# 128 bytes in front of the shared tensors of a two-layer trunk, and the last tile's root on ScalarE

## The chip, the cores and the metric

The kernel runs on one core of a Trainium2 chip. The metric is the device time of one execution in microseconds (us); the median of the runs before the change is 1285.44 us. Engines are named as in the profile: PE (TensorE, with PEld for its weight loads), DVE (VectorE), ACT (ScalarE), POOL (GpSimd) and SP (SyncE, here a queue of DMAs).

## The reference

Two decoder layers over 512 rows of 1024 numbers, all in f32. `mod` comes from a conditioning vector.

```python
for l in range(2):
    h = x * (1 + sc1) + sh1
    y = hybrid_mixer(h, ...)          # one input projection; window attention and top-k attention; w_o
    x = layer_norm(ALPHA * x + (1 + gt1) * y, ln1_g[l], ln1_b[l])
    h = x * (1 + sc2) + sh2
    y = (silu(h @ w_gate) * (h @ w_up)) @ w_down      # D_FF = 2816 = 22 chunks of 128
    x = layer_norm(ALPHA * x + (1 + gt2) * y, ln2_g[l], ln2_b[l])
return x
```

`layer_norm` is `(x - mean) * (var + 1e-5) ** -0.5 * g + b`.

## The kernel before

**Split products.** Every large product is made of three: each operand is kept as a rounded high half and the low rest (`w_hi`, `w_lo`; `hT_hi`, `hT_lo`; `gu_hi`, `gu_lo`), and PE runs high x high, high x low, low x high into one bank (`split_product`, L627 to L631; `fresh_piece`, L685 to L698, does the same in another order for a piece whose low half may come late). In each of these one operand is loaded as weights (128 x 128, the stationary one, a PEld row) and the other streams past it (up to 512 columns, the moving one). In a row of the profile the moving operand is named first: `bank<-w_hi,gu_hi` streams `w_hi` past `gu_hi`.

**Stages of a layer.** Input projection (five chunks of columns) with index scores and top-k between them; attention over 64 heads-by-tiles (scores, softmax, transposes of the probabilities into `pT`, values by `pT` against `v_a` or `v_b`); the output projection in two halves of columns (phases WO0, WO1); then the feed-forward part in two groups g of 12 and 10 chunks: `gate_up` (stationary w, moving hT, result to `gu_hi` and `gu_lo`) and `down` (stationary gu, moving w) in two halves, phases DN00, DN01, DN10, DN11. Weights come in pieces of 128 x 1024 through a ring of four slots; ACT makes `w_hi`, DVE makes `w_lo`.

**The order at the end.** The last phase, DN11 of layer 1, is finished tile by tile (`finish_tile`, 4 tiles of 128 rows). Per tile DVE then runs `residual` (L1793, L1796, L1801), `moments` (L1807, L1808, which asks for the root by the semaphore `rs_asked`), and `output_tile`: two halves of (x - mean) * g (L1823), a wait for them, a wait on `rs_done`, two halves of x * root + b (L1830), each of which lets SP send 256 KB out. POOL makes the root, a power of -1/2 on 128 x 1 numbers (`rsqrt`, L476).

**Where tensors lie.** SBUF tensors are allocated one behind the other, each rounded up to 32 bytes per partition. Two groups share one region after `exp_first`: the tensors of attention (L167 to L179) and those of the feed-forward part (L196 to L200). In the compiled kernel before they start at these bytes of a partition:

```
tensor            start     remainder by 512
w_raw, w_hi, w_lo 16512, 32896, 49280    128
xs, hT_hi, hT_lo  65664, 82048, 98432    128
ada_w, ada_acc, g_row, ident, ones, band 128 (each)
pq, pk            162304, 178688           0
v_b, v_a          182784, 185856           0
wi (128 bytes)    188928                   0
qT, kiT, kT       189056, 205440, 207488 128
scores, pT        215680, 220288         128
gu_hi, gu_lo      162304, 186880           0
silu_g, gu, ztmp  211456, 215552, 219648   0
```

A block of 128 columns is 512 bytes, so every stationary block of a tensor and every 512-column moving piece of one has the remainder of its tensor.

Of the kernel before, what the change touches and what calls it, by code (L numbers as in the profile page):

```python
# [11 lines left out]
ACT = mybir.ActivationFunctionType  # L12

P = 128
D_MODEL, SEQ, DEPTH = 1024, 512, 2
# [10 lines left out]
T = SEQ // P  # L26
# [90 lines left out]
def build_trunk(nc, x, c_col, positions, inv_freq, weights, w_ada, b_ada, b_gate, ln_col, ln_row, sinks, g_col, out):  # L117
    with ExitStack() as ctx:
        def sb(name, shape, dt=F32, on=ctx):
            return on.enter_context(nc.sbuf_tensor(name, shape, dt))  # L120

        def sem(name):
            return ctx.enter_context(nc.semaphore(name))
# [16 lines left out]
        ident = sb("ident", [P, P])  # L140
# [13 lines left out]
        rs_in = sb("rs_in", [P, 32])  # L154
        rs_out = sb("rs_out", [P, 32])
# [5 lines left out]
        recip = sb("recip", [P, 2, HEADS])  # L161
        top8 = sb("top8", [P, T, 8])
        exp_first = sb("exp_first", [P, 1])


        with ExitStack() as att:
# [82 lines left out]
        av_done = sem("av_done")  # L249
        rs_asked = sem("rs_asked")  # L250
        rs_done = sem("rs_done")
        y_ready = sem("y_ready")
        y_transposed = sem("y_transposed")
        yT_hi = sem("yT_hi")
# [90 lines left out]
        def at_roped(l, c, t):  # L345
            return (12 * l if c % 2 == 0 else 8 * l) + 4 * (c // 2) + t + 1
# [10 lines left out]
        def rs_index(l, r):  # L357
            return 16 * l + r
# [100 lines left out]
        def _(pool):  # L459
# [12 lines left out]
            def rsqrt(l, r):  # L472
                n = rs_index(l, r)

                pool.wait_ge(rs_asked, n + 1)
                nc.gpsimd.tensor_tensor(rs_out[:, n:n + 1], rs_in[:, n:n + 1], minus_half[:], ALU.pow)\  # L476
                    .then_inc(rs_done, 1)
# [81 lines left out]
            for l in range(DEPTH):  # L559
                if l == 0:  # L560
                    ada_fetch(2 * KD + 4 + RING)
                    pool.wait_ge(tables_ready, 1)
                if l == 0:
                    ada_fetch(3 * KD + 4)
                else:
                    for t in range(T):
                        rope(l, 0, t)
                pool.wait_ge(roped, at_roped(l, 0, T - 1))
                for g in range(KV_HEADS):
                    other = slice((1 - g) * HD, (2 - g) * HD)  # L570
                    nc.gpsimd.memset(kT[other, :, g, :], 0.0).then_inc(keys_zeroed, 1)
                    pool.wait_ge(keys_zeroed, 2 * l + g + 1)
                if l == 0:
                    pool.wait_ge(small_in, 16 * 4)
                if l == 0:
                    ada_fetch(ASIDE_FROM + RING)
                for t in range(T):
                    rope(l, 2, t)
                for t in range(T):
                    rope_keys(l, t)  # L580
                for i in range(64 + LAG_ROOT):
                    if i in ASIDE_AT and l == 0:
                        ada_fetch(ASIDE_FROM + RING + ASIDE_AT.index(i) + 1)
                    if i in ROPE_AT:
                        rope(l, 4, ROPE_AT.index(i))
                    if i == ROPE_AT[-1]:
                        pool.wait_ge(roped, at_roped(l, 4, T - 1))
                        pool.dma_start(scratch[:], b_gate[2 * l].to_broadcast([P, D_MODEL])).then_inc(gate_in[0], 16)
                    if (i - LAG_ROOT) % 8 == 7 and i > LAG_ROOT:
                        rsqrt(l, (i - LAG_ROOT) // 8)  # L590
                    if i in AFFINE_AT and l > 0:
                        affine(2 * l, AFFINE_AT.index(i))
                    if i in GAIN_AT:
                        gain(l, GAIN_AT.index(i))
                    if i in WO_AT:
                        gained_low_half(l, WO_AT.index(i))
                if l == 0:
                    ada_fetch(5 * KD + RING)
                ln_rows(2 * l + 1)
                for t in range(T):  # L600
                    rsqrt(l, 8 + t)
                if l == 0:
                    base = 5 * KD + RING
                    with pool.Fori(0, FG[0] // 2) as i:
                        for j in range(KD):

                            pool.wait_ge(ada_used, i * KD + (base + j - RING + 1))
                            pool.dma_start(ada_w[:, j % RING, :], w_ada[i + (base + j) // KD, (base + j) % KD])\
                                .then_inc(ada_in[j % RING], 16)
                    fetched[0] = base + KD * FG[0] // 2  # L610
                    ada_fetch(6 * DEPTH * KD)
                ln_rows(2 * l + 2)
                for t in range(T):
                    rsqrt(l, 12 + t)


# [648 lines left out]
        def _(act):  # L1265
# [197 lines left out]
            for l in range(DEPTH):  # L1463
                for c in range(2):
                    if c == 1:
                        convert(l, C0P[2] + 2)
                    for t in range(T):
                        if (l, c) != (0, 0):
                            evacuate(l, c, t)
                        if c == 0 and t == 1:  # L1470
                            convert(l, C0P[1] + 2)
                    convert(l, C0P[c + 1] + 3 + c)
                for t in range(T):
                    copy_q(l, 0, t)
                convert(l, C0P[3] + 1)
                copy_keys(l, 1)
                for n in range(6):
                    for h in range(4):
                        relu(l, n // 2, 4 * (n % 2) + h)
                    if n == 0:  # L1480
                        convert(l, C0P[3] + 2)
                    elif n <= T:
                        evacuate(l, 2, n - 1)
                convert(l, C0P[4] + 3)
                for t in range(T):
                    evacuate(l, 3, t)
                for t in range(T):
                    copy_q(l, 2, t)
                convert(l, C0P[4] + 4)
                nc.scalar.activation(exp_first[:], ident[:, 0:1], ACT.Exp)  # L1490
                copy_keys(l, 3)
                attention(l)
                for t in range(T):
                    convert(l, WO_P + 4 + t + 1)
                for t in range(2):
                    build_h(2 * l + 1, t, 0, 0)
                convert(l, GU_P[0] + 3)
                for t in range(2, T):
                    build_h(2 * l + 1, t, 0, GU_P[0] + 4)
                feed(l, 0)  # L1500

                act.wait_ge(h_lo, at_tile(2 * l + 1, T - 1))
                act.wait_ge(h_hi, at_tile(2 * l + 1, T - 1))
                act.dma_start(scratch[:], b_gate[2 * l + 1].to_broadcast([P, D_MODEL])).then_inc(gate_in[1], 16)
                convert(l, GU_P[1] + 4)
                feed(l, 1)
                convert(l, NP)
                if l + 1 < DEPTH:
                    for t in range(2):
                        build_h(2 * l + 2, t, 4, 0)  # L1510
                    convert(l + 1, 3)
                    for t in range(2, T):
                        build_h(2 * l + 2, t, 4, 4)

# [2 lines left out]
        def _(dve):  # L1519
# [4 lines left out]
            def step(ins):  # L1524

                steps[0] += 1
                ins.then_inc(dve_step, 1)
                dve.wait_ge(dve_step, steps[0])
# [288 lines left out]
            def output_tile(t):  # L1817

                r = rs_index(DEPTH - 1, 12 + t)
                dve.wait_ge(row_in, 32 * 2 * DEPTH)  # L1820
                for half in range(2):
                    cols = slice(half * HALF, (half + 1) * HALF)
                    m = nc.vector.scalar_tensor_tensor(out=xs[:, t, cols], in0=xs[:, t, cols],  # L1823
                                                       scalar=mean_var[:, t, 0:1], in1=g_row[:, cols],
                                                       op0=ALU.subtract, op1=ALU.mult)
                step(m)
                dve.wait_ge(rs_done, r + 1)
                for half in range(2):
                    cols = slice(half * HALF, (half + 1) * HALF)
                    nc.vector.scalar_tensor_tensor(out=xs[:, t, cols], in0=xs[:, t, cols],  # L1830
                                                   scalar=rs_out[:, r:r + 1], in1=b_row[:, cols],
                                                   op0=ALU.mult, op1=ALU.add).then_inc(out_ready, 1)
# [357 lines left out]
```

## Time and profile before

| | us |
|---|---|
| median of 3 runs (1285.26 to 1285.64) | 1285.44 |
| the profiled execution | 1285.4 |
| its span, first to last instruction | 1283.7 |
| PE busy | 1240.9 |
| DVE, ACT, POOL busy | 801.4, 508.6, 274.9 |

The profiled execution lies at the median; 1.7 us of it lie outside the span. A row of the timeline gives start and duration of an instruction in us from the span's start; because matmuls are pipelined, their durations overlap, and the pace of PE is the distance from one start to the next. A row of groups gives a line, its operands, the count, the total busy time, the mean duration of one in ns, and the engine's idle time before them.

### The profile page before, as it was taken

How to read it: one execution, taken by the hardware profiler on the slowest of the kernel's cores; microseconds unless marked ns; L12 is line 12 of the kernel's file. 1: busy time of each engine (PE TensorE's matmuls, PEld its weight loads, DVE VectorE, ACT ScalarE, POOL GpSimd, SP SyncE). 2: the span in 40 equal slices, each digit the busy share in tenths (PEclk: the TensorE clock that was granted, in tenths of full speed). 3: DMA queues.
4: the chain of work that ended last, by engine and by line, in shares of the span. 5: the costliest groups of instructions: out<-in, count | busy, mean ns of one | idle time of the engine just before them, and what ended most of it. 6: DMA issues, size and time to landing. Idle time of an engine off the chain costs nothing. (4 is left out here: it accounts for less than half of the span.)

```text
span 1283.7 us, 18344 instructions
## 1 busy us (share of the span) xinstructions
PE 1240.9 (97%) x6394; PEld 1031.5 (80%) x6394; DVE 801.4 (62%) x1399; ACT 508.6 (40%) x1024; POOL 274.9 (21%) x282
## 2 busy tenths in 40 slices
PE   5999989999999999999999999999999999999996
PEld 5778877889888788888888788788988878888885
DVE  6888997776776764333776699756733364433337
ACT  4555568354333112222144566852633321222210
POOL 4027237501111010000007466670000000000001
PEclk9999999999999999999999999999999999999999
DMA  9672011434788554232423210121332234222311
GB/s 357 242 273 81 33 50 54 149 113 157 271 276 273 171 178 149 98 98 98 165 98 99 66 66 1 51 67 66 99 112 90 95 104 140 92 93 95 98 50 66
DMA packets 44850, 158.30 MB, mean 123 GB/s; under 512 B 5872, under 2 KB 5872, under 8 KB 44784
## 3 DMA queue, kind: packets, MB, share of 16 engines
q1 hardware_dynamic: 30528, 109.07, 24.8%
q0 software_dynamic: 12960, 47.19, 10.9%
q10 hardware_dynamic: 1296, 1.17, 0.3%
q8 instruction: 40, 0.66, 0.2%
q14 instruction: 26, 0.21, 0.1%
HBM read 155.31 MB, written 2.10 MB: 123 GB/s over the span
## 5 line engine op out<-in xcount | busy, mean ns | idle before, releaser
L629 PE MATMUL bank<-hT_hi,w_hi 128*128 128x512 f32 x640 | 249.7, 390 | 0.0
L630 PE MATMUL bank<-hT_lo,w_hi 128*128 128x512 f32 x640 | 249.3, 390 | 0.0
L631 PE MATMUL bank<-hT_hi,w_lo 128*128 128x512 f32 x640 | 249.3, 390 | 0.0
L1957 DVE TENSOR_TENSOR w_lo<-w_raw,w_hi 128x1024 fp32r<-128x1024 f32 x88 | 107.8, 1225 | 147.2 <-ACT w_hi L1432 147.2
L1278 ACT ACTIVATE w_hi<-w_raw 128x1024 fp32r<-128x1024 f32 x96 | 100.7, 1062 | 207.9 <-PE bank L631 195.0
L1432 ACT ACTIVATE w_hi<-w_raw 128x1024 fp32r<-128x1024 f32 x88 | 93.0, 1057 | 161.1 <-PE bank L631 155.8
L629 PE MATMUL bank<-w_hi,hT_hi 128*128 128x512 f32 (+2 forms) x392 | 148.1, 378 | 3.0 <-ACT pq L1314 2.0
L1538 DVE TENSOR_TENSOR w_lo<-w_raw,w_hi 128x1024 fp32r<-128x1024 f32 x88 | 114.1, 1311 | 55.6 <-ACT w_hi L1278 54.3
L631 PE MATMUL bank<-w_hi,hT_lo 128*128 128x512 f32 (+2 forms) x392 | 142.6, 364 | 0.0
L630 PE MATMUL bank<-w_lo,hT_hi 128*128 128x512 f32 (+2 forms) x392 | 142.5, 364 | 0.0
L631 PEld LDWEIGHTS bank<-hT_hi,w_lo 128*128 128x128 f32 x640 | 120.2, 188 | 25.2
L629 PEld LDWEIGHTS bank<-hT_hi,w_hi 128*128 128x128 f32 x640 | 120.2, 188 | 24.9
L630 PEld LDWEIGHTS bank<-hT_lo,w_hi 128*128 128x128 f32 x640 | 120.2, 188 | 24.5
L629 PE MATMUL bank<-w_hi,gu_hi 128*128 128x512 f32 x264 | 104.5, 396 | 0.0
L630 PE MATMUL bank<-w_lo,gu_hi 128*128 128x512 f32 x264 | 104.3, 395 | 0.0
L631 PE MATMUL bank<-w_hi,gu_lo 128*128 128x512 f32 x264 | 104.3, 395 | 0.0
L476 POOL TENSOR_TENSOR rs_out<-rs_in,minus_half 128x1 f32<-128x1 f32 x32 | 22.3, 698 | 358.0 <-DVE rs_in L1808 333.6
L1983 DVE TENSOR_TENSOR gu<-bank,silu_g 128x512 f32<-128x512 f32 x44 | 30.4, 692 | 102.3 <-PE bank L631 101.8
L629 PEld LDWEIGHTS bank<-w_hi,hT_hi 128*128 128x128 f32 x392 | 74.0, 189 | 21.6 <-issue 7.0
L1425 ACT ACTIVATE silu_g<-bank 128x512 f32<-128x512 f32 x44 | 26.4, 599 | 156.3 <-PE bank L631 149.8
L631 PEld LDWEIGHTS bank<-w_hi,hT_lo 128*128 128x128 f32 x392 | 73.9, 189 | 11.4
L630 PEld LDWEIGHTS bank<-w_lo,hT_hi 128*128 128x128 f32 x392 | 74.1, 189 | 9.9 <-issue 0.5
(203 smaller groups left out, 2197.4 us busy)
## 6 DMA issues: line engine op xcount, KB each, us to landing
w_raw<-in_weights SPq DMA_DIRECT2D x184, 512.0 KB, 3.5
ada_w<-in_w_ada POOLq DMA_DIRECT2D x80, 512.0 KB, 5.2
ada_w<-in_w_ada SPq DMA_DIRECT2D x4, 512.0 KB, 6.5
qT<-in_w_ada SPq DMA_DIRECT2D x4, 512.0 KB, 10.2
xs<-in_x SPq DMA_DIRECT2D x4, 512.0 KB, 15.6
g_row<-in_ln_row POOLq DMA_DIRECT2D x4, 512.0 KB, 5.2
b_row<-in_ln_row POOLq DMA_DIRECT2D x4, 512.0 KB, 6.3
trunk_out<-xs SPq DMA_DIRECT2D x8, 256.0 KB, 2.1
```

What stands on the lines that cost most here:

```text
L476: nc.gpsimd.tensor_tensor(rs_out[:, n:n + 1], rs_in[:, n:n + 1], minus_half[:], ALU.pow)\
L629: pe.matmul(dst, a_hi, b_hi, start=first, stop=False)
L630: pe.matmul(dst, a_hi, b_lo, start=False, stop=False)
L631: return pe.matmul(dst, a_lo, b_hi, start=False, stop=last)
L1278: nc.scalar.activation(w_hi[:, p % RING, :], w_raw[:, p % RING, :], ACT.Copy).then_inc(hi_ready, 1)
L1425: nc.scalar.activation(silu_g[:, f, :], bank[GU_BANK[g] + 2 * f][:], ACT.Silu)\
L1432: nc.scalar.activation(w_hi[:, s, :], w_raw[:, s, :], ACT.Copy).then_inc(hi_ready, 1)
L1538: nc.vector.tensor_tensor(w_lo[:, p % RING, :], w_raw[:, p % RING, :], w_hi[:, p % RING, :].bitcast(F32), ALU.subtract).then_inc(lo_ready, 1)
L1957: nc.vector.tensor_tensor(w_lo[:, s, :], w_raw[:, s, :], w_hi[:, s, :].bitcast(F32), ALU.subtract).then_inc(lo_ready, 1)
L1983: nc.vector.tensor_tensor(gu[:, f, :], bank[GU_BANK[g] + 2 * f + 1][:], silu_g[:, f, :], ALU.mult).then_inc(gu_ready, 1)
```

## The change

An unnamed tensor of 128 bytes per partition is allocated after `exp_first`, so that every tensor of the shared region starts 128 bytes later. And the root of the last tile of the last layer moves from POOL to ACT and DVE: ACT runs a square root on a constant after its last weight conversion, then waits for `rs_asked` and takes the square root of variance + 1e-5; DVE, between the two halves of L1823 of that tile, waits for the new semaphore `last_root` and takes the reciprocal, which raises `rs_done`.

```diff
         exp_first = sb("exp_first", [P, 1])
+        sb("ahead_of_shared", [P, 32])
...
+        last_root = sem("last_root")
...
                 ln_rows(2 * l + 2)
-                for t in range(T):
+                for t in range(T if l + 1 < DEPTH else T - 1):
                     rsqrt(l, 12 + t)
...
                     for t in range(2, T):
                         build_h(2 * l + 2, t, 4, 4)
+            n = rs_index(DEPTH - 1, 12 + T - 1)
+            nc.scalar.activation(exp_first[:], ident[:, 0:1], ACT.Sqrt)
+            act.wait_ge(rs_asked, n + 1)
+            nc.scalar.activation(rs_out[:, n:n + 1], rs_in[:, n:n + 1], ACT.Sqrt).then_inc(last_root, 1)
...
                     m = nc.vector.scalar_tensor_tensor(out=xs[:, t, cols], in0=xs[:, t, cols],
                                                        scalar=mean_var[:, t, 0:1], in1=g_row[:, cols],
                                                        op0=ALU.subtract, op1=ALU.mult)
+                    if t == T - 1 and half == 0:
+                        dve.wait_ge(last_root, 1)
+                        nc.vector.reciprocal(rs_out[:, r:r + 1], rs_out[:, r:r + 1]).then_inc(rs_done, 1)
                 step(m)
```

## Rows read from the trace of the kernel before

**Rows 1.** The page, busy shares: PE's total, and its granted clock in 40 slices.
```profile
PE 1240.9 (97%) x6394; PEld 1031.5 (80%) x6394; DVE 801.4 (62%) x1399; ACT 508.6 (40%) x1024; POOL 274.9 (21%) x282
...
PEclk9999999999999999999999999999999999999999
```

**Rows 2.** Groups of PE by form: line, operands (moving first), count | busy us, mean ns
```profile
L629 PE MATMUL bank<-hT_hi,w_hi 128*128 128x512 f32 x640 | 249.7, 390 | 0.0
...
L629 PE MATMUL bank<-w_hi,gu_hi 128*128 128x512 f32 x264 | 104.5, 396 | 0.0
...
L692 PE MATMUL bank<-w_hi,gu_lo 128*128 128x512 f32 x88 | 34.6, 393 | 0.0
...
L696 PE MATMUL bank<-w_lo,gu_hi 128*128 128x512 f32 x88 | 27.7, 395 | 0.0
```

**Rows 3.** Timeline of PE in gate_up, layer 1: matmuls 1 and 74 of a stretch.
```profile
1179.70 0.39 PE L629 MATMUL bank<-hT_hi,w_hi 128*128 128x512 f32 x1
...
1196.25 0.39 PE L630 MATMUL bank<-hT_lo,w_hi 128*128 128x512 f32 x1
```

**Rows 4.** Timeline of PE in the output projection, layer 1: matmuls 1 and 96.
```profile
870.05 0.47 PE L629 MATMUL bank<-w_hi,hT_hi 128*128 128x512 f32 x1
...
891.69 0.40 PE L631 MATMUL bank<-w_hi,hT_lo 128*128 128x512 f32 x1
```

**Rows 5.** Timeline of PE in DN00, layer 0: matmuls 1 and 70 of a stretch.
```profile
460.04 0.40 PE L629 MATMUL bank<-w_hi,gu_hi 128*128 128x512 f32 x1
...
476.15 0.39 PE L629 MATMUL bank<-w_hi,gu_hi 128*128 128x512 f32 x1
```

**Rows 6.** Timeline of PE in DN11, layer 1: matmuls 1, 8, 15 and 72 to the end.
```profile
1255.46 0.40 PE L629 MATMUL bank<-w_hi,gu_hi 128*128 128x512 f32 x1
...
1257.09 0.41 PE L630 MATMUL bank<-w_lo,gu_hi 128*128 128x512 f32 x1
...
1258.72 0.41 PE L631 MATMUL bank<-w_hi,gu_lo 128*128 128x512 f32 x1
...
1271.97 0.39 PE L631 MATMUL bank<-w_hi,gu_lo 128*128 128x512 f32 x1
```

**Rows 7.** Groups of PE by form, 128 columns: transposes, and values by probabilities.
```profile
L968 PE MATMUL bank<-ident,pq 128*128 128x128 f32 x272 | 51.8, 277 | 6.2 <-ACT pT L1369 5.0 <-DVE pT L1743 1.1
L990 PE MATMUL bank<-v_b,pT 128*128 128x128 f32 x280 | 40.4, 275 | 0.0
...
L645 PE MATMUL bank<-ident,xs 128*128 128x128 f32 x128 | 16.6, 273 | 1.2 <-issue 1.2
...
L665 PE MATMUL bank<-ones,ada_acc 128*128 128x128 f32 x16 | 1.9, 275 | 0.0
```

**Rows 8.** Timeline at the end of layer 0: DVE at tiles 2 and 3, then PE.
```profile
655.16 0.69 DVE L1793 TENSOR_TENSOR ztmp<-bank,gt_row 128x512 f32<-128x512 f32 x1 [0.27 <-PE bank L631]
...
662.38 0.68 DVE L1793 TENSOR_TENSOR ztmp<-bank,gt_row 128x512 f32<-128x512 f32 x1
...
676.19 0.50 PE L629 MATMUL bank<-w_hi,hT_hi 128*128 128x512 f32 x1 [0.23 <-DVE hT_lo L1639]
```

**Rows 9.** Timeline at the end of layer 1: DVE and POOL, tiles 2 and 3.
```profile
1266.82 0.69 DVE L1793 TENSOR_TENSOR ztmp<-bank,gt_row 128x512 f32<-128x512 f32 x1 [0.22 <-PE bank L631]
...
1272.40 0.69 DVE L1793 TENSOR_TENSOR ztmp<-bank,gt_row 128x512 f32<-128x512 f32 x1 [0.23 <-PE bank L631]
...
1274.82 0.15 DVE L1808 TENSOR_SCALAR rs_in<-mean_var 128x1 f32<-128x1 f32 x1
1274.89 1.40 DVE L1823 SCALAR_TENSOR_TENSOR xs<-xs,mean_var,g_row 128x512 f32<-128x512 f32 x2
1275.05 0.99 POOL L476 TENSOR_TENSOR rs_out<-rs_in,minus_half 128x1 f32<-128x1 f32 x1 [4.59 <-DVE rs_in L1808]
1276.33 1.41 DVE L1830 SCALAR_TENSOR_TENSOR xs<-xs,rs_out,b_row 128x512 f32<-128x512 f32 x2
```

**Rows 10.** ACT's last instruction in the timeline; groups of ACT and DVE with tiny operands.
```profile
1250.15 1.06 ACT L1278 ACTIVATE w_hi<-w_raw 128x1024 fp32r<-128x1024 f32 x1 [4.51 <-PE bank L631]
...
L1490 ACT ACT_TABLE_LOAD x2 | 2.6, 1283 | 0.0
...
L1490 ACT ACTIVATE exp_first<-ident 128x1 f32<-128x1 f32 x2 | 0.4, 202 | 0.0
...
L1761 DVE RECIPROCAL recip<-rowsum 128x8 f32<-128x8 f32 x8 | 1.6, 196 | 0.0
```

## The prediction

> **What bounds the kernel now.** I read the busy shares first. PE works 97% of the span and its granted clock is at the upper level, 2.4 GHz, in every slice in which it works to the end [rows 1]; DVE, the next engine, is at 62%. So a time is made by how many matmuls there are and how far apart they start, and a change in another engine counts only where PE waits for it. Next I read the groups of PE by operands, and there look for two groups that do the same work at a different mean: a split product of 512 columns takes 390 ns where a weight is stationary and hT streams, and 393 to 396 ns where gu is stationary and a weight streams [rows 2]. A duration is not a pace, since matmuls overlap, so last I took starts from the timeline. In gate_up 73 intervals take 1196.25 - 1179.70 = 16.55 us, 226.7 ns each [rows 3]. In `down` the pace has two levels: 16.11 us over 69 intervals, 233.4 ns, in DN00 [rows 5], and 16.51 us over 71 intervals, 232.5 ns, in DN11 [rows 6].
>
> The roles of the operands are not what differs. In the output projection hT is stationary and a weight streams, as in `down`, with the same work on DVE beside it (residuals, w_lo), and 95 intervals take 21.64 us, 227.8 ns, the first of them 0.08 us longer than usual after a transpose [rows 4]. What does differ is the place of the stationary operand: hT starts at remainder 128 by 512, as the weights do; gu starts at 0 (the table of starts ahead). Nor is a single instruction late in `down`: in DN11 one matmul in seven reads 0.41 us, 1.63 us apart, where its neighbours read 0.39 to 0.40 [rows 6]. That looks like two streams that slide past each other and meet at a fixed beat, which in gate_up they don't.
>
> **Part 1, the 128 bytes: down.** After the change gu starts at 162432 and 187008, remainder 128, as weights and hT do. In gate_up the stationary blocks of the weights lie at every multiple of 512 from their start up to 16 KB, and 73 intervals pass over 24 of these blocks in high and low half at 226.7 ns on average [rows 3], so a period longer than 512 would have shown there; I therefore take for gu the pace of pairs that lie at 128 and 128. The count: 22 chunks x 4 tiles x 2 halves x 3 products x 2 layers = 1056 matmuls, which are the 3 x 264 and 3 x 88 of the groups [rows 2]. Of these 480 (all of DN00 and DN01 of both layers but the first 48 each) run at 233.4 ns, the other 576 at 232.5. At 226.7 ns [rows 3] the saving is 480 x 6.7 + 576 x 5.8 = 6.56 us; at 227.8 [rows 4] it is 480 x 5.6 + 576 x 4.7 = 5.40. Between them, at 227.2, it is 6.03 us. All of it is on PE's path, since PE does not idle ahead of these groups (0.0 in each) [rows 2].
>
> What is late next? Two places where DVE follows PE closely. At the end of layer 1 a tile costs PE 24 matmuls, 5.58 us, and DVE is idle 0.22 to 0.23 us before each [rows 9]; at 227.2 ns the tile is 5.45 us, 0.13 less, so DVE still waits for PE, by 0.09 us. The cover there nearly ends, and a further gain on PE would be DVE's. At the end of layer 0 DVE waits 0.27 us before tile 2 but not before tile 3, and PE later waits 0.23 us for DVE's last hT_lo [rows 8]: what PE saves on tile 3 (24 x 5.3 ns = 0.13 us) does not come through. I subtract 0.14 us. The weights don't get late: PE frees a slot every 24 matmuls, some 5.5 us, and converting a piece takes ACT 1.06 us [rows 10].
>
> **Part 1: attention.** The same 128 bytes move pq, pk, v_a and v_b from 0 to 128, and qT, kT, kiT and pT from 128 to 256. So the words "the same remainder as h and the weights" hold for gu but not for pT: pT had that remainder, because `wi` is itself 128 bytes long, and loses it. Between partners the distance stays: pT and v are 128 apart before and after, qT and kT are 0 apart. Transposes of pq and pk come to lie like those of xs. No price shows in the rows: a 128-column transpose of xs (128 against 128) takes 273 ns, of pq (0 against 128) 277; pT against v takes 275, ada_acc against ones (128 against 128) also 275 [rows 7]. I take 0, nearest to these rows, and as bounds 2 ns on each of the 544 products of values, 1.1 us either way.
>
> **Part 2, the last root.** Before, POOL's power runs from 1275.05 to 1276.04, while DVE works on L1823 until 1276.29; L1830 starts at 1276.33, 0.04 after DVE's own work and 0.29 after POOL's [rows 9]. The root is covered already, so taking it from POOL saves nothing. What it adds: on ACT the constant's square root with a table load, 1283 + 202 ns, and then the wait; ACT's last work ends at 1251.21 [rows 10], 23 us before the wait is met, and nothing is queued behind. After rs_in (1274.97) POOL started within 0.08 us [rows 9]; a square root of 202 ns [rows 10] after the same delay ends at 1275.25, about 0.3 us before the first half of L1823 is through. On DVE the wait stands ahead of the reciprocal, the second half of L1823, both halves of L1830 and, behind them, SP's last two sends, so the reciprocal is on the path. Its price isn't in the trace as such. From below: a 128 x 1 instruction in the same chain delays the next by 0.07 us (1274.82 to 1274.89) [rows 9]. From above: a reciprocal in full, 196 ns, and with it the overlap of the two halves of L1823 (1.40 us against twice 0.745, some 0.08), together 0.28. I take 0.15 us, nearer to the first. POOL loses its instruction, with nothing behind it. If the square root came late, DVE would stand for the difference; a table load on the path would be 1.3 us.
>
> **The sum.** -6.03 + 0.14 + 0 + 0.15 = -5.74 us on the profiled execution's 1285.4, which is also the median: 1279.7. With the bounds: -6.56 + 0.07 - 1.1 gives 1277.8; -5.40 + 0.14 + 0.28 + 1.1 gives 1281.5.
>
> **The rivals.**
> No gain: the pace of gu has nothing to do with its remainder, but with its place high in the partition or with what DVE writes into it. For: gu is the only operand of its kind in that region, so the trace has no second case with another start there. Against: the beat of seven, and 128-byte steps are all that change while both paces stand over hundreds of matmuls. Time: 1285.4 + 0.15 = 1285.6.
> The Trainium skill, "TensorE: Matmul & The Clock Gate", in "Step-by-step: what each phase is for", has it that PE reads its moving operand and its next weights by two separate ports, and that "Loading the next tile's weights doesn't steal SBUF read bandwidth from the running matmul". By that rule the start of gu can't matter and the change gives this rival's time. The trace does not agree that all stationary operands are alike: 232.5 against 227.8 ns in the same roles [rows 4, 6].
> Attention pays for it: it is the start against 128 that counts for each stationary operand, whoever its partner is, and pT and qT, moved to 256, take over gu's price. With 544 loads of pT and some 350 of qT at 5.8 ns each: 5.2 us back, 1284.9. Against: pq, at 0, shows 4 ns over xs at most [rows 7], part of which lies in other waits.
> Slower: the phase between the streams is not set by the remainder but by where they meet, and the new start brings them together at every matmul rather than one in seven. For: one and the same remainder gives two levels, 233.4 and 232.5 [rows 5, 6], so it isn't the remainder alone. The long matmul of the beat reads some 15 ns over its neighbours [rows 6]; at 8 ns over today's mean, 1056 matmuls cost 8.4 us more: 1294. It decides against the change from 0.0 on, and visibly from 2.4 ns a matmul.
>
> **How the numbers follow.** The forecast has 0.80, no gain 0.10, attention paying 0.05, slower 0.05. A difference of 0.2%, 2.6 us, is about what a measurement of this kernel can tell from no change. The forecast lies beyond it over its whole range, 1277.8 to 1281.5; some of attention's price may fall due without all of it, so I draw the upper end out by a quarter of it, to 1283.0, and the lower to 1277.5. Faster: 0.80 and a little of attention's case, 0.81; same 0.14; slower 0.05.
>
> **What would show it.** Right: groups of `down` at 390 to 391 ns, starts 226.7 to 227.8 ns apart in DN00 and DN11 alike, no beat of 0.41; the four phases `down` of a layer 3 us shorter; gate_up unchanged; L990 within 2 ns; between the halves of L1823 a reciprocal, and L1830 0.07 to 0.3 us later after rs_in. Wrong: gu still at 395 ns (no gain), L990 and L957 some 6 ns longer (attention pays), ACT's table load or square root after the first half of L1823, or DVE no longer idle before the last tiles, in which case the gain ends there.

## The result

The changed kernel takes 1275.77 us (median of 4 runs, 1275.30 to 1276.25), the kernel before, run beside it, 1285.54 us (4 runs, 1285.26 to 1286.56). The ratio is 0.9923, with a 95% interval from 0.9905 to 0.994: 9.8 us, where 5.7 us were forecast, and below the range (1277.5 to 1283.0).

The page of the changed kernel, its head and some groups (line, engine, operands, count | busy us, mean ns | idle before). Line numbers of the changed kernel's engine programs are 2 to 10 higher than before.

```profile
span 1274.6 us, 18347 instructions
...
PE 1235.8 (97%) x6394; PEld 1031.6 (81%) x6394; DVE 801.5 (63%) x1400; ACT 510.5 (40%) x1027; POOL 274.2 (22%) x281
...
L631 PE MATMUL bank<-hT_hi,w_hi 128*128 128x512 f32 x640 | 249.5, 390 | 0.0
...
L631 PE MATMUL bank<-w_hi,gu_hi 128*128 128x512 f32 x264 | 102.9, 390 | 0.0
...
L632 PE MATMUL bank<-w_lo,gu_hi 128*128 128x512 f32 x264 | 102.7, 389 | 0.0
```

The difference between the two groups of [rows 2] is gone: gu is at 389 to 390 ns, as hT is. The pace shows it better. The timeline of PE in the changed kernel, in DN00 of layer 1 (matmuls 1 and 76 of a stretch) and in DN11 of layer 1 (the last 72):

```profile
1060.42 0.39 PE L694 MATMUL bank<-w_hi,gu_lo 128*128 128x512 f32 x1
...
1077.42 0.39 PE L631 MATMUL bank<-w_hi,gu_hi 128*128 128x512 f32 x1
...
1250.19 0.39 PE L631 MATMUL bank<-w_hi,gu_hi 128*128 128x512 f32 x1
...
1266.29 0.39 PE L633 MATMUL bank<-w_hi,gu_lo 128*128 128x512 f32 x1
```

17.00 us over 75 intervals are 226.7 ns, 16.10 over 71 are 226.8, where [rows 5, 6] gave 233.4 and 232.5. [rows 5] are of layer 0; in layer 1 the same phase of the kernel before takes 17.03 us over 73 intervals, 233.3 ns:

```profile
1060.45 0.40 PE L631 MATMUL bank<-w_hi,gu_lo 128*128 128x512 f32 x1
...
1077.48 0.39 PE L629 MATMUL bank<-w_hi,gu_hi 128*128 128x512 f32 x1
```

The same view at the first and the last matmul of `down`, per layer, tells where the span's 9.1 us lie. Before, then after:

```profile
426.17 0.41 PE L691 MATMUL bank<-w_hi,gu_hi 128*128 128x512 f32 x1
...
661.18 0.39 PE L631 MATMUL bank<-w_hi,gu_lo 128*128 128x512 f32 x1
...
1038.71 0.40 PE L691 MATMUL bank<-w_hi,gu_hi 128*128 128x512 f32 x1
```
```profile
426.61 0.39 PE L693 MATMUL bank<-w_hi,gu_hi 128*128 128x512 f32 x1
...
658.49 0.39 PE L633 MATMUL bank<-w_hi,gu_lo 128*128 128x512 f32 x1
...
1036.21 0.39 PE L693 MATMUL bank<-w_hi,gu_hi 128*128 128x512 f32 x1
```

Up to layer 0's `down` the profiled execution is 0.44 us later. From its first matmul to its last (gate_up of the second group lies between them) it takes 231.88 in place of 235.01 us, 3.13 less; the stretch from there to layer 1's `down` is 0.19 longer (377.72 against 377.53); layer 1's `down` is 3.18 shorter (230.08 against 233.26 up to the last matmul). And then there is the end, which I had forecast 0.15 us longer: from the start of the last matmul to the end of the span 1274.6 - 1266.29 = 8.3 us in place of 1283.7 - 1271.97 = 11.7. That is 3.4 us less. The waits of SP, the DMA queue's own engine, and POOL's drain, an instruction at the end of the block of engine programs that lasts until the engine is done, show why; before, then after (who waited for whom: us, times, longest; then POOL's drain in ns and its start).

```profile
SPq L118 <- PEq L118: 3.7, 1, 3.7
SPq L118 <- DMA trunk_out<-xs: 1.7, 1, 1.7
...
L118 POOLq DRAIN  x1: 8468/8468/8468, 1275.0 to 1275.0; - x1
```
```profile
SPq L118 <- DMA trunk_out<-xs: 1.7, 1, 1.7
...
SPq L118 <- PEq L118: 0.2, 1, 0.2
...
L118 POOLq DRAIN  x1: 8472/8472/8472, 1263.9 to 1263.9; - x1
```

When POOL has issued its last instruction it drains, and at the end of the block all engines wait for each other: before, the last instructions of all of them stand at 1283.5 to 1283.7. There POOL's drain began with the last tile's root at 1275.0 and lasted 8.47 us, to 1283.5, 0.2 us before the span's end; SP had seen the last transfer land and stood 3.7 us at the block's end. (The row names PE's queue; the drain that ends there is POOL's.) After, POOL's last root is tile 2's, the drain ends at 1272.4, 2.2 us before the end, and SP waits 0.2 us: the transfers end last now.

The last tile itself, timeline of DVE and ACT in the changed kernel, answering to [rows 9]:

```profile
1266.71 0.69 DVE L1799 TENSOR_TENSOR ztmp<-bank,gt_row 128x512 f32<-128x512 f32 x1
...
1269.13 0.15 DVE L1814 TENSOR_SCALAR rs_in<-mean_var 128x1 f32<-128x1 f32 x1
1269.20 0.74 DVE L1829 SCALAR_TENSOR_TENSOR xs<-xs,mean_var,g_row 128x512 f32<-128x512 f32 x1
1269.32 0.20 ACT L1519 ACTIVATE rs_out<-rs_in 128x1 f32<-128x1 f32 x1 [21.78 <-DVE rs_in L1814]
1269.86 0.15 DVE L1835 RECIPROCAL rs_out<-rs_out 128x1 f32<-128x1 f32 x1
1269.94 0.73 DVE L1829 SCALAR_TENSOR_TENSOR xs<-xs,mean_var,g_row 128x512 f32<-128x512 f32 x1
1270.70 1.42 DVE L1840 SCALAR_TENSOR_TENSOR xs<-xs,rs_out,b_row 128x512 f32<-128x512 f32 x2
```

From L1799 to L1840 DVE takes 3.99 us, before 1276.33 - 1272.40 = 3.93: the reciprocal costs 0.06. ACT's root is ready at 1269.52, 0.34 us before the reciprocal.

### The profile page after: what moved, and what is told of

It reads as the page before. It is cut to its first block and busy times, and to the rows that moved or that the text cites. A ratio compares the mean times of both kernels' runs of the same rounds, so it can differ in the third digit from the quotient of the medians.

```text
span 1274.6 us, 18347 instructions
## 1 busy us (share of the span) xinstructions
PE 1235.8 (97%) x6394; PEld 1031.6 (81%) x6394; DVE 801.5 (63%) x1400; ACT 510.5 (40%) x1027; POOL 274.2 (22%) x281
```

## The experiments

Each kernel ran beside the kernel before (medians of 1285.2 to 1285.6 us, single executions up to 1286.8). Where a measured time stands without a range, it is of one execution. "Pace" is the distance of starts in a stretch of `down`, layer 1, read from the timeline as above.

### Each part alone

The padding without the root:

```diff
         exp_first = sb("exp_first", [P, 1])
+        sb("ahead_of_shared", [P, 32])
```

> The kernel before with the 128 bytes alone; the last root stays on POOL. Theory (two separate gains that add): down's starts are 226.7 ns apart, 1056 x 5.8 to 6.7 ns = 6.1 us are saved, the end after the last matmul stays at 11.7 us; 1279.4 us. Rival (the end became shorter because PE finished its tiles sooner, or tail and pad depend on each other): the end after the last matmul is some 8.3 us here as well, 1276 us.

Measured: 1279.65 us (1279.32 to 1280.01), ratio 0.9952 (0.9936 to 0.9969). PE's last matmul, `down`'s group, and SP's waits:

```profile
L631 PE MATMUL bank<-w_lo,gu_hi 128*128 128x512 f32 x264 | 102.7, 389 | 0.0
...
1265.81 0.39 PE L632 MATMUL bank<-w_hi,gu_lo 128*128 128x512 f32 x1
...
SPq L118 <- PEq L118: 3.7, 1, 3.7
```

The matmuls end 6.2 us earlier than before (1265.81 against 1271.97), and the end behind them is as long as it was (span 1277.6, so 11.7 us). The rival falls: the end did not become shorter because PE was faster.

The root without the padding (the edit is against the changed kernel):

```diff
-        sb("ahead_of_shared", [P, 32])
```

> The kernel before with the last root on ACT and DVE alone; no padding. Theory (POOL's last instruction is followed by a drain of 8.47 us, which held the end back by 3.7 us): down as before at 232.5 to 233.4 ns, the span ends when SP has waited for the last transfer, 3.6 us earlier; 1281.9 us. Rival (the root was covered, it was worth -0.15 us, and the whole gain is the padding's): 1285.6 us.

Measured: 1282.21 us (1282.06 to 1282.45), ratio 0.9972 (0.9961 to 0.9982). `down` has its old duration, and SP waits 0.2 us in place of 3.7:

```profile
L631 PE MATMUL bank<-w_lo,gu_hi 128*128 128x512 f32 x264 | 104.2, 395 | 0.0
...
1272.28 0.39 PE L632 MATMUL bank<-w_hi,gu_lo 128*128 128x512 f32 x1
...
SPq L118 <- PEq L118: 0.2, 1, 0.2
```

Of the span of 1280.6 us 8.3 lie behind the last matmul. So the root alone is worth 3.3 us, the padding alone 5.9; together 9.2, and 9.8 were measured for both. In the profiled spans the two add up: 3.1 and 6.1 us, and 9.1 for both.

### What POOL's last instruction costs

The changed kernel, with one tiny instruction put back at POOL's end, off every path of data:

```diff
                 for t in range(T if l + 1 < DEPTH else T - 1):
                     rsqrt(l, 12 + t)
+            pool.wait_ge(rs_asked, rs_index(DEPTH - 1, 12 + T - 1) + 1)
+            nc.gpsimd.memset(minus_half[:], -0.5)
```

> The changed kernel with one more instruction on POOL: after its last root it waits until the last tile's root is asked for and then writes 128 x 1 constants that nobody reads again. Theory (the drain behind POOL's last instruction): POOL's drain starts at the time of the last tile again, the span ends some 3.5 us later, 1279.3 us. Rival (POOL's power was slow, or it and DVE held each other up): the constants cost 0.1 us and nobody waits for them, 1275.8 us.

Measured: 1279.01 us (1278.38 to 1279.71), 3.2 us over the changed kernel. PE's last matmul, POOL's instruction, its drain, SP's wait:

```profile
1266.70 0.39 PE L635 MATMUL bank<-w_hi,gu_lo 128*128 128x512 f32 x1
...
1269.76 0.10 POOL L618 MEMSET minus_half<- 128x1 f32 x1 [4.43 <-DVE rs_in L1816]
...
L118 POOLq DRAIN  x1: 7543/7543/7543, 1269.7 to 1269.7; - x1
...
SPq L118 <- PEq L118: 2.7, 1, 2.7
```

The instruction takes 0.10 us and nobody reads its result, yet SP waits 2.7 us again. The drain is 7.54 us with an instruction of 0.10 inside, and 8.47 with a root of 0.99 inside [rows 9]: about 7.45 us follow POOL's last instruction in both. The end behind the last matmul is 1277.5 - 1266.70 = 10.8 us, 2.5 over the changed kernel's 8.3 and 0.9 under the 11.7 of before. So of what the change saves there, some 2.5 us are due to there being a late instruction on POOL at all, and 0.9 to the root's being a longer one; the 3.5 us expected of the end were 1.0 too many. That the time came so near to the 1279.3 expected is in part chance: 0.4 us of the difference between the two profiled executions lie ahead of layer 0's `down`. If POOL and DVE held each other up, that can be no more than a part of the 0.9.

### Does attention care?

The padding in front of the feed-forward tensors only, so that attention's stay where they were:

```diff
         with ExitStack() as ffn:
+            sb("ahead_of_ffn", [P, 32], on=ffn)
```

> The kernel before with the 128 bytes in front of the tensors of the feed-forward part only: gu at remainder 128, pq, v, qT, kT and pT where they were. Theory (attention's products don't care): the same time as with the padding in front of both groups, 1279.4 us, L990 and L957 at their durations of before. Rival (pq and v gain, or pT and qT lose, from 128 bytes): a time away from the padding's by over 1 us, made up between 100 and 240 us and between 720 and 860 us of the span.

Measured: 1279.19 us (1279.13 to 1280.29), ratio 0.9951 (0.9934 to 0.9967), the padding's own time within 0.5 us. And the other way round, with all of attention's tensors at the remainder of the weights:

```diff
             wi = sb("wi", [P, T, HEADS], on=att)
+            sb("behind_wi", [P, 96], on=att)
```

> The changed kernel with 384 more bytes behind wi: qT, kiT, kT, scores and pT at remainder 128 again, so that pT has what v, h and the weights have. Theory (128-column products of attention don't depend on it): the changed kernel's time, 1275.8 us, values by probabilities at 275 ns. Rival (the price of gu is attention's too): 3 ns less on 544 products of values and some of the scores, 1273 to 1274 us.

Measured: 1275.93 us (1275.90 to 1275.99), ratio 0.9922 (0.9905 to 0.9939), the changed kernel's time. The group of values by probabilities in the changed kernel (pT 128 bytes from v) and here (pT as v):

```profile
L992 PE MATMUL bank<-v_b,pT 128*128 128x128 f32 x280 | 40.4, 275 | 0.0
```
```profile
L993 PE MATMUL bank<-v_b,pT 128*128 128x128 f32 x280 | 40.4, 275 | 0.0
```

Neither pT's loss of the remainder nor its return can be seen. Products of 128 columns in f32, which these are, show no price at either distance. The scores (kT against qT) were 0 apart in all kernels, so they were not put to this test. (The words on blocks in "Where tensors lie" don't hold for v: a tile of it takes 768 bytes, so by 512 every other tile lies 256 bytes off its tensor's start. By 256, the period found below, all tiles of v are at the distances named here.) The stretch from layer 0's last `down` to layer 1's, which holds all of layer 1's attention, takes 377.5 to 377.7 us in every kernel of this document.

### What about the remainder by 512?

All of these have the root on ACT and DVE. The first moves weights, hT and gu together to 0, with 384 bytes in front of everything and 128 in front of the feed-forward tensors, in place of `ahead_of_shared`:

```diff
+        sb("ahead_of_all", [P, 96])
         w_raw = sb("w_raw", [P, RING, PW])
...
         with ExitStack() as ffn:
+            sb("ahead_of_ffn", [P, 32], on=ffn)
```

> 384 bytes in front of all tensors and 128 in front of the feed-forward ones: weights, hT and gu all at remainder 0. Theory (what counts is the distance of the two operands, not their start): 226.7 to 227.3 ns in gate_up, in the output projection and in down, 1275.8 us. Rival (remainder 128 is good by itself): 232 ns or more in all three, 25 us longer or more, 1300 us.

Measured: 1275.47 us, and the stretch of `down` (77 matmuls):

```profile
1060.27 0.39 PE L632 MATMUL bank<-w_hi,gu_hi 128*128 128x512 f32 x1
...
1077.49 0.39 PE L633 MATMUL bank<-w_lo,gu_hi 128*128 128x512 f32 x1
```

17.22 us over 76 intervals, 226.6 ns. Remainder 128 has no merit of its own; the distance of the two operands counts. The next five vary it, each by the size n of the padding in front of the feed-forward tensors (`ahead_of_ffn`, [P, n], alone and in place of `ahead_of_shared`): n = 16, 64, 96, 40 and 80, in the order in which they ran.

> The changed kernel with 64 bytes in place of 128, and in front of the feed-forward tensors only: gu at remainder 64, weights at 128. Theory (only the same remainder by 512 gives the undisturbed pace): down at 230 ns or more, 3 to 7 us over the changed kernel, 1279 to 1283 us. Rival (any start but remainder 0 will do): 227 ns, 1275.8 us.

> As the last one with 256 bytes: gu at remainder 256, as far above the weights as it was below them before. Theory (same remainder by 512): 232 to 234 ns as at 0, 1282 us. Rival (any start but 0, or a period of 128): 227 ns, 1275.8 us.

> The changed kernel with 384 bytes in front of the feed-forward tensors alone: gu at remainder 384, 256 bytes from the weights. Theory (the same remainder by 512): 229 to 234 ns, 1279 to 1283 us. Rival (a period of 256): 227 ns, 1275.8 us.

> As the last one with 160 bytes: gu at remainder 160, only 32 bytes from the weights. Theory in its sharp form (exactly the same remainder): over 228 ns, 1277 us or more. Rival (the farther apart, the longer: 64 bytes gave 228.9 ns, 128 gave 232.4 to 233.3): about 228 ns, 1276.7 us.

> As the runs before it with 320 bytes: gu at remainder 320, 192 bytes above the weights. Theory as the runs so far leave it (the distance counts, with a period of 256 bytes: 0 and 256 give 226.7 ns, 128 above and 128 below 232.4 to 233.3, 64 below 228.9): 192 above is the same as 64 below, 228.9 ns in all of down, 1278.3 us. Rival (no period of 256; 256 bytes happened to be a good distance): another pace, 231 to 234 ns, 1281 to 1283 us.

First and last matmul of the stretch, in this order: 75, 74, 76, 74 and 75 matmuls.

```profile
1060.41 0.39 PE L632 MATMUL bank<-w_lo,gu_hi 128*128 128x512 f32 x1
...
1077.35 0.39 PE L693 MATMUL bank<-w_hi,gu_hi 128*128 128x512 f32 x1
```
```profile
1060.45 0.39 PE L632 MATMUL bank<-w_lo,gu_hi 128*128 128x512 f32 x1
...
1077.48 0.40 PE L633 MATMUL bank<-w_hi,gu_lo 128*128 128x512 f32 x1
```
```profile
1060.39 0.39 PE L693 MATMUL bank<-w_hi,gu_hi 128*128 128x512 f32 x1
...
1077.39 0.39 PE L694 MATMUL bank<-w_hi,gu_lo 128*128 128x512 f32 x1
```
```profile
1060.31 0.40 PE L631 MATMUL bank<-w_hi,gu_hi 128*128 128x512 f32 x1
...
1077.34 0.40 PE L632 MATMUL bank<-w_lo,gu_hi 128*128 128x512 f32 x1
```
```profile
1060.35 0.39 PE L633 MATMUL bank<-w_hi,gu_lo 128*128 128x512 f32 x1
...
1077.29 0.39 PE L694 MATMUL bank<-w_hi,gu_lo 128*128 128x512 f32 x1
```

The last column is of one execution each, but for the first and the third row; a difference of 1 us there says little, while the pace of one kernel repeats within 0.1 ns in both layers.

| gu at, by 512 | bytes from the weights | pace in ns | us |
|---|---|---|---|
| 0 (before) | 128 below | 233.4 in DN00, 232.5 in DN11 | 1285.54, root on POOL |
| 64 | 64 below | 228.9 | 1278.32 |
| 128 (the change) | 0 | 226.7 | 1275.77 |
| 160 | 32 above | 233.3 | 1282.45 |
| 256 | 128 above | 233.3 | 1282.17 |
| 320 | 192 above | 228.9 | 1278.02 |
| 384 | 256 above | 226.7 | 1276.93 |

Two theories and a rival fell here. 64 bytes below the weights the pace is 228.9 ns, neither the 230 or more of the theory nor the 227 of its rival. The period isn't 512: 256 bytes from the weights the pace is undisturbed (the 1.2 us by which this one execution is above the changed kernel are not in `down`). With a period of 256, 192 above is the same as 64 below, and 128 above the same as 128 below; both pairs agree in their pace, the first pair as forecast before it ran. Nor is it so that the nearer, the better: 32 bytes away gives one of the highest paces of all, 64 bytes a middle one.

One kernel tried many distances in one run: each chunk of gu 32 bytes farther on than the one before, with 128 bytes in front of the feed-forward tensors alone.

```diff
-            gu_hi = sb("gu_hi", [P, FG[0], SEQ], F32R, on=ffn)
+            gu_hi = sb("gu_hi", [P, FG[0], SEQ + 8], F32R, on=ffn)
```

(and `gu_lo` likewise).

> gu starts at remainder 128, but each of its chunks takes 32 bytes more than before, so chunk f lies at 128 + 32 f: 0 to 352 bytes from the weights. Theory (same remainder by 512): the first chunks at 227 ns, all others at 229 to 238, as many levels as there are distances; 1279 to 1282 us. Rival (blocks of 64 or 128 bytes): every second or fourth chunk at 227 ns. A pace under 226 ns at some distance would show a better place than the same remainder.

Measured: 1281.16 us; in the same stretch 232.1 ns on average over 73 intervals. Its group, and the first and last matmul of the stretch:

```profile
L632 PE MATMUL bank<-w_lo,gu_hi 128*128 128x512 f32 x264 | 104.1, 394 | 0.0
...
1060.56 0.39 PE L632 MATMUL bank<-w_lo,gu_hi 128*128 128x512 f32 x1
...
1077.50 0.39 PE L633 MATMUL bank<-w_hi,gu_lo 128*128 128x512 f32 x1
```

The time came within the forecast, the reason for it did not: no chunk runs at 227 ns. Chunks follow each other within a few matmuls, and the mean pace of a chunk is between 230 and 234 ns in all of them, the first included. But this kernel did not put a chunk at one distance either. 12 chunks of 2080 bytes make gu_hi 384 bytes longer by 512, so gu_lo starts at remainder 0, and each of its chunks lies 128 bytes below the place by 512 of the same chunk in gu_hi: in the first, two products of three are at distance 0 and the third at 128. Whether an undisturbed pace needs a run of matmuls at one distance is therefore not shown. The run only says that this mixture isn't better.

## Why the prediction was wrong

**The step that failed is in part 2**: "The root is covered already, so taking it from POOL saves nothing", and "POOL loses its instruction, with nothing behind it". Behind it stood POOL's drain, 7.45 us, and behind that the end of the block. I asked only whether the root was covered where its value is used (it was: the chain from L1799 to L1840 got 0.06 us longer, not shorter), not when its engine would be done. The trace of before had the row, in a view that I didn't take for the end of the span: SP's waits, with 3.7 us for another engine's end. The term was put at +0.15 us and is -3.4; with it the sum gives 1276.1, inside the measured 1275.30 to 1276.25. e2 and e4 show it from both sides, by taking POOL's last instruction away (3.3 us) and by putting another, shorter one there (2.5 us of the end come back).

**Down** was right in size and in its path: 6.03 us forecast, 6.3 measured in the two stretches above (3.13 + 3.18), since the pace came to 226.7 ns, that of [rows 3], rather than the middle value of 227.2, which was half made of the 227.8 of [rows 4] with the 0.08 us of a first interval in it. The terms of part 1 by themselves give 1285.4 - 6.03 + 0.14 = 1279.5, and 1279.65 was measured with the padding alone. The reason given for it is right only in part: the distance to the weights counts (e7), but by 256 and not by 512 (e9, e12). My argument from the blocks of gate_up could exclude periods over 512 and not shorter ones.

**What is late next**: the loss at the end of layer 0 was put at 0.14 us. It is some 0.1: from the last matmul of `down` to the one that waits for hT_lo it is 673.61 - 658.49 = 15.12 us, where it was 676.19 - 661.18 = 15.01 [rows 8]. But it comes by another wait than the one named, which is as long as before, 0.22 us. PE in the changed kernel:

```profile
663.55 0.73 PE L698 MATMUL bank<-w_lo,hT_hi 128*128 128x512 f32 x2 [0.15 <-DVE w_lo L1544]
...
673.61 0.50 PE L631 MATMUL bank<-w_hi,hT_hi 128*128 128x512 f32 x1 [0.22 <-DVE hT_lo L1645]
```

The kernel before has no wait at that place. "The weights don't get late" looked at ACT's half of the conversion; DVE's half, w_lo, queues behind the finishing of the tile and does get late. (The whole stretch to layer 1's `down`, 0.19 us longer, doesn't show this by itself: in e2, with the old pace, it is 0.16 longer.) At the end of layer 1 PE still leads: tiles follow 5.44 us apart, 24 matmuls at 226.7 ns, and DVE starts on the last tile 1266.71 - 1266.29 = 0.42 us after the last matmul, before 1272.40 - 1271.97 = 0.43.

**Attention** was put at 0, and e3 and e11 agree within 0.5 us. That the change's words hold for gu but not for pT made no difference.

**The reciprocal** was put at 0.15, with 0.07 as its lower bound; it is 0.06. ACT's table load lies at 1246.04, 23 us ahead of the root, as forecast.

**The rivals.** No gain fell with e1, slower with the pace, attention paying with e3 and e11. The beat of seven matmuls [rows 6] is one of several: in layer 1's DN00 of the kernel before, starts lie 229 and 237 ns apart in turn. At 256 DN00 and DN11 have the two levels of before, 233.3 and 232.5 ns; at 64 and 320 both run at 228.9. "TensorE: Matmul & The Clock Gate" of the Trainium skill, in "Step-by-step: what each phase is for", says that the next weights' load takes no bandwidth from the running matmul. The traces do not agree for these products: PE reads gu only as weights, and with gu's place alone the pace goes from 226.7 to 233.3 ns. That PE's two reads disturb each other at some distances is the nearest reading; how, the runs don't show.

Ahead of layer 0's `down` the profiled executions differ: its first matmul starts between 0.3 us earlier (e7) and 1.2 us later (e9) than in the kernel before, 0.44 later in the changed one. Why stays open; it limits what a single time says here.

## What to carry to other kernels

Before calling a last instruction covered, ask of every engine when it ends, not only when its result is used: the block did not end before the last drain, and POOL's took some 7.45 us after its last instruction here, so POOL should be done 7.5 us or more before the last transfer lands. And where two groups of the same matmuls differ in pace, compare the addresses of their two operands by 256 bytes; a padding of 128 bytes per partition cost no time here.

## What the runs showed of the hardware

- POOL's drain at the block's end: 7.54 us with a constant write of 0.10 us inside, 8.47 us with a root of 0.99 us; DVE's drain took 1.45 us with the 1.42 us of L1840 inside, ACT's 0.23 us with a root of 0.20.
- A matmul of a split product with 512 columns at 2.4 GHz starts every 226.7 ns where the stationary operand lies 0 or 256 bytes from the moving one by 512, every 228.9 at 192 above or 64 below, every 232.4 to 233.4 at 32 above and at 128 above or below.
- Values by probabilities, products of 128 columns in f32 (275 ns each), showed no such dependence at 0 and 128.
